# Four PSUM banks for the first projections, the memory's transposes inside the first later chunk, and both halves of x asked for in front of the table

## The chip, the cores and the metric

One core of one Trainium2 chip runs the whole kernel. The metric is device time in microseconds (us): the median of several executions. Beside it stands one profiled execution, whose trace is read here. The engines are TensorE (PE, with its weight loads as PEld), VectorE (DVE), ScalarE (ACT), GpSimd (POOL) and SyncE (SP), which issues most of the DMA transfers. In the profile L475 is the one line through which every matmul passes, L479 that of the transposes on PE, L1059 that of ACT's functions, and L1361, L1364 and L1367 are those of DVE's arithmetic helpers.

## The reference

One block of a hybrid model on 256 tokens of width 1024, all in float32. What matters here is its beginning:

```python
h = rms_norm(x, attn_norm_g)                       # 256 x 1024
(g_q, g_k, g_v, g_z, g_b, g_a, n_q, ...) = split(h @ w_in)
qkv = silu(causal_depthwise_conv(concat[g_q, g_k, g_v], 4 taps))
o_a = gated_delta_rule(l2norm(c_q), l2norm(c_k), c_v, log_decay(g_a), sigmoid(g_b))
```

Then come sparse attention with three branches, a mix of the two, cross attention to a memory `mem` of 256 rows (which has an rms norm of its own), a mixture of 32 experts with 4 per token (weights of 12 MB each), and a last norm.

## The kernel before

The engines run programs of their own and meet at semaphores; the order on each engine is written out by hand.

**Weights of the projections.** They come in chunks of 256 columns (1 MB) through `ring`, which has four slots. SP asks for chunk n when PE has done chunk n - 4 (`proj_done`). A chunk is 2 halves of 8 products on PE (two matmul instructions for each product in float32, so 32 instructions in the trace), and it fills one PSUM bank `PB[...]` of 512 columns.

**The first twelve chunks** are q, k and v of the delta rule. PE runs them in a loop of three turns of four chunks; chunk n goes to bank n % 2, and waits for `ring_in` (its weights) and for `proj_taken`, which ACT raises when it has copied a bank. ACT raises it by 2 at the very start, so that two chunks may run ahead. ACT copies a chunk from its bank to `raw` (two buffers), DVE runs the four taps of the convolution from `raw` to `cy` (two buffers, `conv_ok`), ACT takes the sigmoid of `cy`, POOL multiplies the two into `cT` (`mul_ok`). ACT's program has the copy of the next chunk behind the sigmoid of the one before.

ACT reaches its first copy only behind other work, in this order: the norm of x, the norm of the memory (which needs the load of `mem`, asked for by SP behind `rows_in` and `wba_in`), two sigmoids, the decay's exponentials, three small transfers.

**After the twelve chunks** PE transposes the normed memory (`norm_T(1)`: 16 transposes into banks 2 to 5), then TP (8 transposes into bank 6), and then begins the later chunks ("fillers", z first), which it lays between the steps of the delta rule: `fill(goal)` runs products until the count is reached, into bank n % 2. `fill(lead_goal)` is the first whole filler chunk. DVE multiplies the transposed memory by its gain (`norm_out(1, t, mT)`, `hT_n`) and copies TP's transposes to `TK`. A loop over the eight pairs of heads follows, which starts with a matmul for sums of squares; it needs POOL's squares (`sq_ok`) and `hT_n` at 8.

**The opening.** SP asks for the first half of x, then for the table `C` (identity, masks, and eps as its last column), then for the second half of x, then for gains and the first weights. ACT computes for each half t the sum of squares, then Ln and Exp, which need eps from the table. DVE scales the rows; PE transposes them with the identity of the table and, between the two halves, the rows of gains (`cols_tr`), which DVE copies to `colsA` and `colsB` ahead of the scaling of the second half. DVE writes `hT` with the gain. PE warms up before that with 12 matmuls on a tile of zeros.

**The experts.** They are a stream of 2 MB units into nine buffers; SP asks for unit n when PE has released unit n - 9 (`unit_used`), and for the first eight of them behind points of the projections (`mixed`, `proj_done`).

Of the kernel before, what the change touches and what calls it, by code (L numbers as in the profile page):

```python
# [16 lines left out]
KT = D // P  # L17
SEQ = 256
TT = SEQ // P
HEADS = 8  # L20
# [3 lines left out]
CONV = 4  # L24
# [4 lines left out]
NE = 32  # L29
# [4 lines left out]
EPS = 1e-6  # L34
# [19 lines left out]
K_CMPM = K_CMPA + TT * NCMP  # L54
K_E = K_CMPM + TT * NCMP
K_SEL = K_E + NE
K_EPS = K_SEL + NE
NK = K_EPS + 1

R_ROT, R_COS, R_SIN = 0, ROT, ROT + SEQ  # L60
NR = ROT + 2 * SEQ
# [2 lines left out]
RING = 4  # L64


def constants():

    c = np.zeros((P, NK), np.float32)
    j, i = np.meshgrid(np.arange(P), np.arange(P), indexing="ij")  # L70
    c[:, K_ID:K_ID + P] = j == i
    c[:, K_TRIU:K_TRIU + P] = j <= i
    c[:, K_STRICT:K_STRICT + P] = j < i
    c[:, K_ONES:K_ONES + P] = 1
    c[:, K_CAUSAL:K_CAUSAL + P] = np.where(i <= j, 0, NEG)
    c[:, K_IOTA:K_IOTA + P] = i % CAP
    lv = np.zeros((1, 1), np.float32)
    for t in range(TT):
        q = t * P + np.arange(P)[:, None]
        ok = np.arange(NCMP)[None] * CMP_STRIDE + CMP_LEN - 1 <= q  # L80
        c[:, K_CMPA + t * NCMP:K_CMPA + (t + 1) * NCMP] = np.where(ok, 0, NEG)
        c[:, K_CMPM + t * NCMP:K_CMPM + (t + 1) * NCMP] = ok
    c[:, K_E:K_E + NE] = np.arange(NE)
    c[:, K_SEL:K_SEL + NE] = np.arange(P)[:, None] % NE == np.arange(NE)
    c[:, K_EPS] = EPS
    r = np.zeros((ROT, NR), np.float32)
    half = ROT // 2
    for m in range(half):
        r[m + half, R_ROT + m] = -1
        r[m, R_ROT + m + half] = 1  # L90
    freq = np.exp(np.float32(-math.log(500000.0)) * np.arange(half, dtype=np.float32) * np.float32(2.0 / ROT))
    ang = np.arange(SEQ, dtype=np.float32)[None] * freq[:, None].astype(np.float32)
    r[:, R_COS:R_COS + SEQ] = np.tile(np.cos(ang), (2, 1))
    r[:, R_SIN:R_SIN + SEQ] = np.tile(np.sin(ang), (2, 1))
    return c, lv, r


def build(nc, a):
# [58 lines left out]
    lead_goal = PRODUCTS  # L157
# [13 lines left out]
    with ctx:  # L171
# [27 lines left out]
        hT = spare[:, 0:KT * SEQ].rearrange("p (a b) -> p a b", b=SEQ)  # L199
        xkT = spare[:, KT * SEQ:(KT + XH) * SEQ].rearrange("p (a b) -> p a b", b=SEQ)  # L200
        xv = spare[:, (KT + XH) * SEQ:].rearrange("p (a b) -> p a b", b=XH * DH)
        C = sb("C", [P, NK])
# [9 lines left out]
        TK = sb("TK", [P, 4, TT, HEADS])  # L212
        gates = sb("gates", [P, TT, 3 * HEADS])
        stat = sb("stat", [P, 5, 3, TT])
        small = sb("small", [P, 96])
# [19 lines left out]
        raw = E(2, 2, SEQ + CONV - 1)  # L235
# [66 lines left out]
        xqT, xoT = big[:, 24:28, :], big[:, 28:32, :]  # L302


        names = """zeros_ok gsplit x1_in rows1_in c_in rope_in rows_in x_in mem_in wba_in ab_in w2_in rt_in gbrow_in bias_in fg_in out_out
        cols_tr rinv_n xn_n tr_n hT_n
        res_mm res_ok ba_mm ba_ok ba_tr ba_sig sp_lin sp_exp gc_ok gc_exp tp_ok tp_tr pads
        proj_done proj_taken conv_ok sig_ok mul_ok
# [18 lines left out]

        ident = C[:, K_ID:K_ID + P]
        ones = C[:, K_ONES:K_ONES + P]
        eps = C[:, K_EPS:K_EPS + 1]  # L330
        one = C[:, K_ONES:K_ONES + 1]

        def gain(n):
# [70 lines left out]
        def _(sp):  # L404
            for t in range(TT):
                sp.dma_start(X[:, t, :], a["x"][0, t * P:(t + 1) * P, :]).then_inc(s[("x_in", "x1_in")[t]], 16)
                if t == 0:
                    sp.dma_start(C[:, :], a["tab"]).then_inc(s["c_in"], 16)
            gains_in(sp, ("mem_norm_g", "ffn_norm_g"), s["rows1_in"])
            sp.dma_start(rowsB[64:65, :], a["gdn_norm_g"]).then_inc(s["rows1_in"], 16)  # L410
            def unit(n):
# [61 lines left out]
        def _(pe):  # L473
# [13 lines left out]
            def norm_T(n):  # L487

                for t in range(TT):
                    turn_tile(n, t)  # L490
# [29 lines left out]
                    last = tr(PB[6][0:HEADS, j * SEQ + t * P:j * SEQ + (t + 1) * P], ba[:, t, j * HEADS:(j + 1) * HEADS])  # L520
            last.then_inc(s["ba_tr"], 1)

            def chunk(slot, nth, turn, src, tok=False, tiles=2, half=None, kt=KT):

                bank = PB[slot % 2]
                if half in (None, 0):
                    pe.wait_ge(ring_in[slot], nth)
                    pe.wait_ge(s["proj_taken"], turn)
                w = rw(slot) if kt == KT else ring[:, slot, 0:kt * SLOT].rearrange("p (k n) -> p k n", k=kt)
                for i in range(2):  # L530
                    if half is not None and i != half:
                        continue
                    for k in range(kt):
                        if tok:
                            last = mm(bank[:, i * SLOT:(i + 1) * SLOT], src[:, k, i * P:(i + 1) * P], w[:, k, :], k == 0, k == kt - 1)
                        else:
                            last = mm(bank[:, i * SEQ:(i + 1) * SEQ], w[:, k, i * P:(i + 1) * P], src[:, k, :], k == 0, k == kt - 1)
                if half in (None, 1):
                    last.then_inc(s["proj_done"], 1)
# [2 lines left out]
                chunk(n % RING, 16 * (n // RING + 1), n + 1, src, **kw)  # L542


            with pe.Fori(0, 3) as it:
                for j in range(RING):
                    chunk(j, 16 * it + 16, 4 * it + (j + 1), hT)

            norm_T(1)
            pe.wait_ge(s["tp_ok"], 1)  # L550
            for q in range(4):
                for t in range(TT):
# [5 lines left out]
            def fill(goal):  # L558

                goal = min(goal, all_goal)  # L560
                for j in range(filled[0], goal):
                    n, i, k = fillers[j // PRODUCTS], j // KT % 2, j % KT
                    if (i, k) == (0, 0):
                        pe.wait_ge(ring_in[n % RING], 16 * (n // RING + 1))
                        pe.wait_ge(s["proj_taken"], n + 1)
                        if n == N_BA:
                            pe.wait_ge(s["z_ok"], 1)
                    out = PB[n % 2][:, i * SEQ:(i + 1) * SEQ]
                    src = mT if N_XKV <= n < N_VS else oaT if n >= N_BA else hT
                    if N_XKV + 2 <= n < N_VS:  # L570
                        last = mm(out, src[:, k, i * P:(i + 1) * P], rw(n % RING)[:, k, :], k == 0, k == KT - 1)
                    else:
                        last = mm(out, rw(n % RING)[:, k, i * P:(i + 1) * P], src[:, k, :], k == 0, k == KT - 1)
                    if (i, k) == (1, KT - 1):
                        last.then_inc(s["proj_done"], 1)
                filled[0] = max(filled[0], goal)


            fill(lead_goal)
            pe.wait_ge(s["gbrow_in"], 16 * 3)  # L580
            pe.wait_ge(s["hT_n"], 8)
# [475 lines left out]
        def _(act):  # L1057
            def fn(out, in_, f=ACT.Copy, **kw):
                return act.activation(out, in_, f, **kw)  # L1059

            def norm(n, t, src, junk):

                fn(junk[:, t, :], src[:, t, :], ACT.Square, accum_out=stat[:, n, 0, t:t + 1])
                act.drain()
                if n == 0:
                    act.wait_ge(s["c_in"], 16)
                fn(stat[:, n, 1, t:t + 1], stat[:, n, 0, t:t + 1], ACT.Ln, scale=1.0 / D, bias=eps)
                act.drain()
                fn(stat[:, n, 2, t:t + 1], stat[:, n, 1, t:t + 1], ACT.Exp, scale=-0.5).then_inc(s["rinv_n"], 1)
# [38 lines left out]
            with act.Fori(0, 3) as it:  # L1108
                for j in range(RING):
                    act.wait_ge(s["proj_done"], 4 * it + (j + 1))  # L1110
                    act.wait_ge(s["conv_ok"], 4 * it + (j + 1))
                    fn(raw[:, j % 2, :, CONV - 1:], PB[j % 2].rearrange("p (a b) -> p a b", b=SEQ)).then_inc(s["proj_taken"], 1)
                    act.wait_ge(s["conv_ok"], 4 * it + (j + 3))
                    fn(csg[:, j % 2, :], cy[:, j % 2, :], ACT.Sigmoid).then_inc(s["sig_ok"], 1)
            act.preload_act_table_set("natural_log_exp_and_others")
# [241 lines left out]
        def _(dve):  # L1357
# [21 lines left out]
            def norm_out(n, t, dst):  # L1379
                gcol = {0: gain(0), 1: gain(2), 2: gain(1), 3: gain(3)}[n]  # L1380
                for j in range(2):
                    dve.wait_ge(s["tr_n"], 4 * n + 2 * t + j + 1)
                    f = slice(4 * j, 4 * j + 4)
                    tt(dst[:, f, t * P:(t + 1) * P], PB[2 + 2 * t + j].rearrange("p (a b) -> p a b", b=P), bc(gcol[:, f], P), ALU.mult).then_inc(s["hT_n"], 1)

            dve.memset(zeros, 0.0).then_inc(s["zeros_ok"], 1)
            scale_rows(0, 0, X, Xn)
            dve.wait_ge(s["cols_tr"], 1)
# [46 lines left out]
            with dve.Fori(0, 3) as it:  # L1435
                for j in range(RING):
                    dve.wait_ge(s["proj_taken"], 4 * it + (j + 3))
                    dve.wait_ge(s["mul_ok"], 4 * it + (j + 1))
                    for tap in range(CONV):
                        for i in range(2):  # L1440
                            y = cy[:, j % 2, i * SEQ:(i + 1) * SEQ]
                            x = raw[:, j % 2, i, tap:tap + SEQ]
                            w = colsA[:, bass.ds(8 * it + (tap * 24 + 2 * j + i), 1)]
                            last = ts(y, x, w, ALU.mult) if tap == 0 else stt(y, x, w, y, ALU.mult, ALU.add)
                        if tap < CONV - 1:
                            dr()
                    last.then_inc(s["conv_ok"], 1)
            for t in range(TT):
                norm_out(1, t, mT)
            dve.wait_ge(s["tp_tr"], 1)  # L1450
            dve.tensor_copy(TK[:, :, :, :].rearrange("p a b c -> p (a b c)"), PB[6][:, 0:4 * TT * HEADS])


            dr()
# [27 lines left out]
            for j in range(BL - 1):  # L1482
                n = BL - 1 - j
# [415 lines left out]
```

## Time and profile before

| what | value |
|---|---|
| time, median of 3 runs | 1492.67 us (1490.49 to 1493.09) |
| time of the profiled execution | 1490.97 us |
| its span, first to last instruction | 1489.2 us |
| PE busy | 1389.4 us, 93% of the span |
| DVE, ACT and POOL busy | 430.0, 212.5 and 69.9 us |
| granted PE clock, mean | 0.988 of full speed |
| DMA | 470.55 MB, mean 316 GB/s |

The time is the span and 1.8 us around it. Busy shares are means over stages that differ: what a change in one stage is worth is to be read from that stage and from the chain of work that ended last. A matmul's end is modelled in the records, so a busy PE isn't PE at its peak.

### The profile page before, as it was taken

The numbers are of one execution on the slowest core, as the hardware profiler recorded it, in microseconds if no ns is written. First come the engines' busy times: TensorE is split into PE (matmuls) and PEld (weight loads), VectorE is DVE, ScalarE is ACT, GpSimd is POOL, SyncE is SP. The second block draws the span as 40 slices with busy tenths as digits, with TensorE's granted clock in tenths as the row PEclk, the third lists the DMA queues.
The fourth block names the chain that finished last, engine by engine and source line by source line (L and its number), as shares of the span: only waits on it lengthen the run. The fifth ranks groups of instructions, "written<-read, shape, count | busy, mean of one in ns | idle before, by whom it ended". The sixth has DMA issues, their size and how long they took to land.

```text
span 1489.2 us, 16869 instructions
## 1 busy us (share of the span) xinstructions
PE 1389.4 (93%) x7164; PEld 775.9 (52%) x7164; DVE 430.0 (29%) x858; ACT 212.5 (14%) x441; POOL 69.9 (5%) x69
## 2 busy tenths in 40 slices
PE   8999999998889999999999898998998998989986
PEld 7887978877778884344343233332332332333322
DVE  3654750143331232212222212211221222122213
ACT  3114213222340220000000000000000000000002
POOL 1212100005200000000000000000000000000000
PEclk9999999999999999999999999999999999999999
DMA  7452333363126838999999999999999999999994
GB/s 233 134 165 89 111 124 102 104 220 129 39 86 235 344 140 333 428 428 429 428 428 429 429 429 428 430 429 429 428 429 430 428 429 429 429 429 429 429 429 190
DMA packets 91885, 470.55 MB, mean 316 GB/s; under 512 B 8187, under 2 KB 63828, under 8 KB 67236
## 3 DMA queue, kind: packets, MB, share of 16 engines
q1 hardware_dynamic: 88500, 468.02, 77.0%
q0 software_dynamic: 656, 1.27, 0.3%
q8 instruction: 57, 0.93, 0.3%
q10 hardware_dynamic: 2656, 0.19, 0.1%
q14 instruction: 16, 0.13, 0.0%
HBM read 468.39 MB, written 1.05 MB: 315 GB/s over the span
## 4 chain that ended last, share of the span: by engine, by line
PE 56%; DMA 35%; DVE 6%; ACT 1%; issue 1%; DVEq 0%; ACTq 0%; SPq 0%
PE psum L475 55%; DMA early<-in_w_gate_up 20%; DMA ring<-in_w_gate_up 8%; DMA early<-in_w_down 5%; DVE early L1361 2%; PE psum L479 2%; DVE mb L1486 1%; DMA spare<-in_w_in 1%; DVE small L1587 1%; ACT early L1059 1%; DMA early<-in_mem 0%; DVE early L1367 0%; ACT big L1059 0%; DVE small L1364 0%; DVE small L1361 0%
## 5 line engine op out<-in xcount | busy, mean ns | idle before, releaser
L475 PE MATMUL psum<-early,big 128*64 128x512 f32 (+1 forms) x2096 | 468.0, 591 | 40.7 <-DMA early<-in_w_gate_up 21.6
L475 PEld LDWEIGHTS psum<-early,big 128*64 128x64 f32 (+1 forms) x2096 | 146.8, 138 | 325.1 <-issue 242.6
L475 PE MATMUL psum<-spare,ring 128*128 128x256 f32 (+1 forms) x1152 | 250.8, 377 | 3.4 <-ACT early L1059 3.4
L475 PEld LDWEIGHTS psum<-spare,ring 128*128 128x128 f32 x1152 | 211.8, 195 | 33.7 <-ACT early L1059 3.8
L475 PE MATMUL psum<-ring,big 128*64 128x512 f32 (+1 forms) x864 | 195.2, 548 | 12.9 <-DMA ring<-in_w_gate_up 7.7
L1364 DVE TENSOR_SCALAR big<-psum 128x512 f32<-128x512 f32 x64 | 41.3, 686 | 479.8 <-PE psum L475 479.8
L1059 ACT ACTIVATE big<-psum 128x512 f32<-128x512 f32 x108 | 62.6, 596 | 777.4 <-PE psum L475 402.6
L1361 DVE TENSOR_TENSOR X<-X,psum 128x1024 f32<-128x1024 f32 (+1 forms) x72 | 80.8, 1159 | 230.8 <-PE psum L475 230.8
L475 PEld LDWEIGHTS psum<-ring,big 128*64 128x64 f32 (+1 forms) x864 | 81.9, 149 | 110.3 <-issue 78.3
L475 PE MATMUL psum<-big 128*128 128x128 f32 (+1 forms) x768 | 128.1, 395 | 1.4 <-ACT big L1059 1.4
L475 PEld LDWEIGHTS psum<-big 128*128 128x128 f32 (+1 forms) x768 | 83.8, 193 | 54.1 <-issue 52.4
L475 PE MATMUL psum<-spare,big 128*64 128x512 f32 (+1 forms) x352 | 79.7, 585 | 5.6 <-DMA spare<-in_w_down 5.1
L475 PE MATMUL psum<-early,ring 128*128 128x256 f32 x320 | 73.8, 383 | 0.0
L475 PEld LDWEIGHTS psum<-early,ring 128*128 128x128 f32 x320 | 59.9, 192 | 7.9 <-issue 0.5
L475 PEld LDWEIGHTS psum<-spare,big 128*64 128x64 f32 (+1 forms) x352 | 26.0, 139 | 53.1 <-issue 40.6
L475 PE MATMUL psum<-early 128*128 128x128 f32 (+5 forms) x350 | 50.0, 287 | 1.0 <-ACT early L1059 0.6
L475 PEld LDWEIGHTS psum<-early 128*128 128x128 f32 (+3 forms) x350 | 42.1, 177 | 14.8 <-issue 10.9
L479 PEld LDWEIGHTS psum<-C,big 128*128 128x128 f32 x240 | 29.5, 178 | 30.5 <-issue 26.2
L1059 ACT ACTIVATE early<-psum 128x512 f32<-128x512 f32 (+8 forms) x56 | 29.4, 536 | 112.3 <-PE psum L475 98.5
L1059 ACT ACTIVATE big<-big 128x512 f32<-128x512 f32 (+1 forms) x33 | 22.1, 668 | 148.7 <-DVE big L1364 148.7
L479 PE MATMUL psum<-C,big 128*128 128x128 f32 x240 | 37.6, 294 | 3.5 <-DVE big L1361 3.3
L475 PE MATMUL psum<-bspl,big 96*64 96x512 bf16 x192 | 32.6, 391 | 2.9 <-DVE big L1361 1.5
(169 smaller groups left out, 720.1 us busy)
## 6 DMA issues: line engine op xcount, KB each, us to landing
early<-in_w_gate_up SPq DMA_DIRECT2D x86, 2048.0 KB, 38.7
early<-in_w_down SPq DMA_DIRECT2D x43, 2048.0 KB, 40.2
ring<-in_w_gate_up SPq DMA_DIRECT2D x32, 2048.0 KB, 39.1
ring<-in_w_in SPq DMA_DIRECT2D x34, 1024.0 KB, 5.0
spare<-in_w_down SPq DMA_DIRECT2D x11, 2048.0 KB, 39.4
ring<-in_w_down SPq DMA_DIRECT2D x10, 2048.0 KB, 40.2
spare<-in_w_gate_up SPq DMA_DIRECT2D x10, 2048.0 KB, 37.5
ring<-in_xattn_w_kv SPq DMA_DIRECT2D x4, 1024.0 KB, 4.7
```

The source lines that it names most:

```text
L475: return pe.matmul(out, lhsT, rhs, start=start, stop=stop)
L479: return pe.transpose(out, in_, C[0:n, K_ID:K_ID + n])
L1059: return act.activation(out, in_, f, **kw)
L1361: return dve.tensor_tensor(out, a0, a1, op)
L1364: return dve.tensor_scalar(out, a0, s1, s2, op) if op2 is None else dve.tensor_scalar(out, a0, s1, s2, op, op2)
L1486: dve.stream_shuffle(rowB[(j + 1) % 2][:, :, 0:n - 1], Dc[:, :, j + 2:BL], [j + 1] * BL)
L1587: dve.tensor_reduce(smx[:, i % 2, :], dst if i < 8 else src, AX.X, ALU.max)
```

## The change

1. The twelve chunks use four banks in place of two (chunk n in bank n % 4). The first four are written out, without any wait for `proj_taken`; the loop has two turns of four, and chunk n waits for the copy of chunk n - 4.
2. The transposes of the memory move from in front of TP's transposes to the middle of the first filler chunk, behind a wait for all twelve copies. DVE's copy of `TK` moves in front of the memory's norm.
3. SP asks for both halves of x, then for the table. eps is a column of `small` that DVE writes by a memset at its start (`eps_ok`), and ACT waits for that in place of the table.

```diff
-K_EPS = K_SEL + NE
-NK = K_EPS + 1
+NK = K_SEL + NE
...
-        eps = C[:, K_EPS:K_EPS + 1]
+        eps = small[:, 95:96]
...
             for t in range(TT):
                 sp.dma_start(X[:, t, :], a["x"][0, t * P:(t + 1) * P, :]).then_inc(s[("x_in", "x1_in")[t]], 16)
-                if t == 0:
-                    sp.dma_start(C[:, :], a["tab"]).then_inc(s["c_in"], 16)
+            sp.dma_start(C[:, :], a["tab"]).then_inc(s["c_in"], 16)
...
-            def chunk(slot, nth, turn, src, tok=False, tiles=2, half=None, kt=KT):
-
-                bank = PB[slot % 2]
+            def chunk(slot, nth, turn, src, tok=False, tiles=2, half=None, kt=KT, banks=2):
+
+                bank = PB[slot % banks]
                 if half in (None, 0):
                     pe.wait_ge(ring_in[slot], nth)
-                    pe.wait_ge(s["proj_taken"], turn)
+                    if turn is not None:
+                        pe.wait_ge(s["proj_taken"], turn)
...
-            with pe.Fori(0, 3) as it:
+            for j in range(RING):
+                chunk(j, 16, None, hT, banks=RING)
+            with pe.Fori(1, 3) as it:
                 for j in range(RING):
-                    chunk(j, 16 * it + 16, 4 * it + (j + 1), hT)
-
-            norm_T(1)
+                    chunk(j, 16 * it + 16, 4 * it + (j - 1), hT, banks=RING)
+
             pe.wait_ge(s["tp_ok"], 1)
...
+            fill(lead_goal // 2)
+            pe.wait_ge(s["proj_taken"], 3 * RING + 2)
+            norm_T(1)
             fill(lead_goal)
...
-                if n == 0:
-                    act.wait_ge(s["c_in"], 16)
+                if n == t == 0:
+                    act.wait_ge(s["eps_ok"], 1)
...
-                    fn(raw[:, j % 2, :, CONV - 1:], PB[j % 2].rearrange("p (a b) -> p a b", b=SEQ)).then_inc(s["proj_taken"], 1)
+                    fn(raw[:, j % 2, :, CONV - 1:], PB[j].rearrange("p (a b) -> p a b", b=SEQ)).then_inc(s["proj_taken"], 1)
...
+            dve.memset(eps, EPS).then_inc(s["eps_ok"], 1)
             dve.memset(zeros, 0.0).then_inc(s["zeros_ok"], 1)
...
-            for t in range(TT):
-                norm_out(1, t, mT)
             dve.wait_ge(s["tp_tr"], 1)
             dve.tensor_copy(TK[:, :, :, :].rearrange("p a b c -> p (a b c)"), PB[6][:, 0:4 * TT * HEADS])
+            for t in range(TT):
+                norm_out(1, t, mT)
```

## Rows read from the trace of the kernel before

**Rows 1.** The page: the span, and the transfer rate in its 40 slices.

```profile
span 1489.2 us, 16869 instructions
...
GB/s 233 134 165 89 111 124 102 104 220 129 39 86 235 344 140 333 428 428 429 428 428 429 429 429 428 430 429 429 428 429 430 428 429 429 429 429 429 429 429 190
```

**Rows 2.** Chain that ended last, in order of time: start, length, piece.

```profile
11.45 7.25 DMA early<-in_mem
...
768.06 34.66 DMA early<-in_w_gate_up
```

**Rows 3.** Timeline of ACT: start, length, instruction, [idle before <-releaser].

```profile
36.99 0.60 ACT L1059 ACTIVATE early<-psum 128x512 f32<-128x512 f32 x1
...
53.84 0.58 ACT L1059 ACTIVATE early<-psum 128x512 f32<-128x512 f32 x1
...
59.53 0.58 ACT L1059 ACTIVATE early<-psum 128x512 f32<-128x512 f32 x1
...
107.01 0.60 ACT L1059 ACTIVATE early<-psum 128x512 f32<-128x512 f32 x1 [1.73 <-PE psum L475]
```

**Rows 4.** Timeline of PE, to 125 us.

```profile
18.09 16.19 PE L475 MATMUL psum<-spare,ring 128*128 128x256 f32 x64
37.64 69.33 PE L475 MATMUL psum<-spare,ring 128*128 128x256 f32 x320 [3.36 <-ACT early L1059]
106.81 2.50 PE L479 MATMUL psum<-C,early 128*128 128x128 f32 x24
109.24 7.17 PE L475 MATMUL psum<-spare,ring 128*128 128x256 f32 x32
116.25 1.02 PE L475 MATMUL psum<-early,C 128*128 128x512 f32 x2
```

**Rows 5.** Timeline of SP's queue, to 14 us.

```profile
1.18 0.42 SPq L408 DMA_DIRECT2D C<-in_tab  x1
1.64 0.43 SPq L406 DMA_DIRECT2D X<-in_x  x1
...
12.07 2.96 SPq L438 DMA_DIRECT2D ring<-in_w_in  x2
```

**Rows 6.** Timeline of all engines, opening.

```profile
0.87 0.27 DVE L1386 MEMSET mb<- 128x256 f32 x1 [0.87 <-PEq L1888]
...
6.75 0.29 ACT L1059 ACTIVATE stat<-stat,C 128x1 f32<-128x1 f32 x1 [1.10 <-DMA C<-in_tab]
...
8.37 1.23 PEld L479 LDWEIGHTS psum<-C,early 128*128 128x128 f32 x10
...
8.62 1.06 ACT L1059 ACTIVATE early<-X 128x1024 f32<-128x1024 f32 x1 [1.30 <-DMA X<-in_x]
...
10.04 0.22 DVE L1390 COPY colsB<-psum 128x65 f32<-128x65 f32 x1
...
10.44 0.75 DVE L1364 TENSOR_SCALAR early<-X,stat 128x1024 f32<-128x1024 f32 x1 [0.18 <-ACT stat L1059]
```

**Rows 7.** Stretches: length, busy time by engine, granted PE clock, DMA share, GB/s.

```profile
24.00:25.00 1.00, 1.00 (x6) 0.90 (x5) 0.87 (x2) 1.00 (x1) 0.00 (x0) 1.00 0.06 20
18.10:22.00 3.90, 3.90 (x11) 3.05 (x11) 0.75 (x1) 3.01 (x8) 0.00 (x0) 0.50 1.09 386
30.00:34.28 4.28, 4.28 (x20) 3.43 (x18) 2.77 (x7) 0.00 (x0) 0.00 (x0) 1.00 0.51 178
34.30:37.60 3.30, 0.00 (x0) 0.00 (x0) 0.00 (x0) 1.88 (x2) 0.00 (x0) 1.00 0.64 184
37.60:41.00 3.40, 3.36 (x16) 2.98 (x17) 2.62 (x7) 0.00 (x0) 0.00 (x0) 1.00 0.39 137
```

**Rows 8.** Timeline of all engines, 106 to 117 us.

```profile
111.44 2.48 DVE L1361 TENSOR_TENSOR early<-psum,colsA 128x512 f32<-128x512 f32 x4
...
113.83 0.22 DVE L1451 COPY TK<-psum 128x64 f32<-128x64 f32 x1
114.39 2.04 POOL L1815 TENSOR_TENSOR early<-early 128x512 f32<-128x512 f32 x2 [0.75 <-issue]
```

More of the change, by code:

```diff
@@ L84, in constants @@
     c[:, K_SEL:K_SEL + NE] = np.arange(P)[:, None] % NE == np.arange(NE)
-    c[:, K_EPS] = EPS
     r = np.zeros((ROT, NR), np.float32)
@@ L302, in build @@
         xqT, xoT = big[:, 24:28, :], big[:, 28:32, :]
-        names = """zeros_ok gsplit x1_in rows1_in c_in rope_in rows_in x_in mem_in wba_in ab_in w2_in rt_in gbrow_in bias_in fg_in out_out
+        names = """eps_ok zeros_ok gsplit x1_in rows1_in c_in rope_in rows_in x_in mem_in wba_in ab_in w2_in rt_in gbrow_in bias_in fg_in out_out
         cols_tr rinv_n xn_n tr_n hT_n
@@ L1447, in _ @@
                     last.then_inc(s["conv_ok"], 1)
+            dve.wait_ge(s["tp_tr"], 1)
+            dve.tensor_copy(TK[:, :, :, :].rearrange("p a b c -> p (a b c)"), PB[6][:, 0:4 * TT * HEADS])
             for t in range(TT):
                 norm_out(1, t, mT)
-            dve.wait_ge(s["tp_tr"], 1)
-            dve.tensor_copy(TK[:, :, :, :].rearrange("p a b c -> p (a b c)"), PB[6][:, 0:4 * TT * HEADS])
             dr()
```

## The prediction

> **What bounds the kernel now.** I read the profile from the end backwards. The slices come first [rows 1]: the transfers run at 428 to 430 GB/s in nearly every slice of 37.2 us from the seventeenth (595 us) to the last but one, while slices eleven to sixteen go up and down between 39 and 344 GB/s. So the second half is a stream of expert weights at one constant rate, and the first half is something else. The chain that ended last, in order of time [rows 2], says the same. From 768.06 us it passes from a weight transfer to TensorE (PE) and back again, beginning with a transfer of 34.66 us. Each of those loads is asked for when PE releases a buffer, and the stream became continuous only when PE had come to the experts. A microsecond gained by PE ahead of the stream therefore starts the stream a microsecond earlier, and it then moves the same bytes at the same rate: the end moves by the same microsecond. That is the rule of the sum below.
>
> Ahead of 595 us the chain is mostly PE. The reader is to look at its opening: it does not start on PE. It starts with the load of `mem` (11.45 us, 7.25 us), goes through ScalarE (ACT) and VectorE (DVE) to the ACT copy at 36.99 us [rows 3], and from there to PE, which runs 320 matmuls in one piece from 37.64 us [rows 4]. On PE's own rows the 64 matmuls of chunks 0 and 1 start at 18.09 us, last 16.19 us and end at 34.28 us. Then PE stands still for 3.36 us, for that ACT copy. It is the first `proj_taken` that chunk 2 can use, because chunks alternate between two banks and two of them are granted ahead. After it PE has no gap: 69.33 us for ten chunks, 6.93 us each, then 2.50 us of 24 transposes, 7.17 us of matmuls of the first later chunk, and the first sum of squares at 116.25 us [rows 4].
>
> **Four banks: the gap.** With four banks chunks 2 and 3 wait for their weights alone. The four first loads had all landed by then: chunks 2 and 3 were asked for between 12.07 and 15.03 us, and at 24 to 25 us the transfer rate had fallen to 20 GB/s, with nothing more asked for [rows 5, 7]. PE would start chunk 2 at 34.28 us in place of 37.64 us, and chunk 3 would end at 34.28 + 2 x 6.93 = 48.1 us. Chunk 4 needs the copy of chunk 0, still at 36.99 us: 11 us early. From there on the question is whether the copies keep up. They form a chain of their own, ACT copy, DVE convolution, ACT sigmoid, next copy. While it wasn't waiting for PE it took 59.53 - 53.84 = 5.69 us a chunk [rows 3], less than PE's 6.93 us. Twelve copies at that pace put the last one at about 36.99 + 11 x 5.69 = 99.6 us. PE ends chunk 11 at 34.28 + 69.33 = 103.6 us. PE is the later one by 4.0 us, so PE sets the last copy, as it does today at 107.01 us [rows 3]. Gain: **3.36 us**, the whole gap.
>
> Does the gap cost more than its own length? First the row: the granted clock is 1.00 ahead of the gap, in it and behind it [rows 7], and ten chunks at 6.93 us follow. So I add nothing for the clock. The Trainium skill (TensorE: Matmul & The Clock Gate, section Why this matters for your kernels) warns that an idle gap between matmul bursts sends the array back to half its clock; by that rule ending the gap would give back more than 3.36 us, and by the row it gives 3.36 us alone. The trace doesn't agree with the rule for this gap.
>
> **Transposes of the memory inside the first later chunk.** The same 16 + 8 transposes and the same 32 matmul instructions are issued by PE, in another order: 8 of TP, half of the matmuls, 16 of the memory, the other half. The sum stays 2.50 + 7.17 us. The new wait (all twelve copies taken, since the transposes write banks 2 and 3, which chunks 10 and 11 now use) is hidden: the copy of chunk 11 starts as PE ends it and takes about 0.6 us, while PE has 8 transposes and 3.6 us of matmuls to do. Without that cover it would cost some 0.6 us. Behind the waiting PE stand the memory's norm on DVE and the second half of the chunk. DVE today needs 2.48 us for that norm from 111.44 us and 0.22 us for the copy of TK [rows 8]; in the new order TK goes first, and the norm can follow the transposes, which end some 5.7 us after chunk 11 (116.25 - 106.97 = 9.28 us of work, less the second half of 3.6 us). In today's times: transposes done at 106.97 + 5.7 = 112.7, norm done at about 114.4 us, 1.8 us ahead of PE's need at 116.25 us. What is late next is GpSimd (POOL): two squares start at 114.39 us and take 2.04 us, so the first is there at 115.41 us, 0.84 us ahead of PE [rows 8]. It moves with the last copy, so the 0.84 us stays. Cost: 0.
>
> **x in front of the table.** On SP's queue today stand x0, the table, x1; ACT got the table at 6.75 and x1 at 8.62 us [rows 5, 6]. Table and half of x are of nearly equal size (1021 and 1024 floats in each of 128 partitions), so after the exchange I put x1 at 6.75 us and the table at 8.62 us. With eps written by DVE, ACT no longer waits for the table: the second norm, 1.82 us from its square (8.62 us) to the scaling of x1 (10.44 us), would be through at 8.6 us. But that scaling stands on DVE behind the copies of the gains, 10.04 + 0.22 = 10.26 us, and these need transposes, and so the identity in the table. PE loaded its first weights for them at 8.37 us; now it can't before 8.62 us, 0.25 us later. Copies end at 10.51 us, and the scaling starts at about 10.55 us in place of 10.44 us: a **loss of 0.1 us**, which passes through the norm into hT and to chunk 0. Bounds: if the table came no later than PE's need, the scaling would start at 10.30 us, a gain of 0.14 us; every microsecond by which the table comes later than 8.62 us is a microsecond lost. The memset of eps costs at most the 0.27 us of the larger memset ahead of which it stands [rows 6]; it delays the warm-up matmuls, and the wait for the table hides that. One queue entry moves past one other; the small gains behind them keep their place.
>
> **Sum.** -3.36 + 0.10 = about -3.3 us, with bounds of -3.5 and (table 0.3 us late) -3.0. The profiled execution lasted 1490.97 us, its span 1489.2 us; it would become 1487.7, span 1485.9. It lay 1.70 us under the median of 1492.67. On the median: **1489.4 us**, 0.22% less. A measurement of this kernel can tell some 0.2% from no change, 3.0 us here, so the forecast stands just beyond that bound.
>
> **Rivals.**
> (1) The table costs more, and the gain is cut: no change that can be measured. For it: PE, the gains and hT now all hang on the transfer that comes last, and `w_bn` and the small gains share the engines with it. Against it: the bytes ahead of it are the same as those ahead of x1 today. From 0.3 us later than 8.62 us the whole gain falls below 3.0 us; with 1.5 us it is 1.8 us, time 1490.9.
> (2) Slower: the chain of copies becomes the bound. The four banks let PE run ahead, but the convolutions still use two buffers of `raw` and `cy`. At 6.37 us a chunk from 36.99 us the last copy comes at 107.0 us, as today, and nothing is gained; from 6.64 us on the stage is 3 us slower, and at 7 us it ends at 114 us: time about 1499.7. Against it: 5.69 us was measured with all three engines at work, first taps slowed by POOL included, so it would take 17% more.
> (3) More is gained: the clock. PE ran at half clock (0.50) from 18.1 to 22.0 us [rows 7], and chunks 0 and 1 took 16.19 us where two at 6.93 us make 13.9. If in other executions the gap at 34 us brings such a stretch too, or if x's new order takes away the early one, 2.3 us more go (16.19 - 13.9), up to the 3.4 us of the gap once more: 1486 to 1487. Against it: the gap left the clock at 1.00, and the small matmuls ahead of 18 us stay. The Trainium skill's rule on idle gaps (TensorE: Matmul & The Clock Gate, section Why this matters for your kernels) would have it so.
>
> **How the numbers follow.** Chances: forecast 0.72, (1) 0.13, (2) 0.05, (3) 0.10. Within the forecast the three runs shown scatter over 2.6 us, so medians of two kernels differ by about 1 us for no reason, and I give the forecast's own time 1488 to 1491; some six in ten of it lie beyond 3.0 us. Faster: 0.72 x 0.62 + 0.10 = 0.55. Slower: 0.05, less what of (2) stays small, 0.04. Same: the rest, 0.41. The range, 1486.5 to 1492.0, takes in most of (1) and the near half of (3), and leaves out (2).
>
> **What the profile after would show.** PE: chunks 0 to 11 in one piece of about 85.5 us from 18.2 us, no gap at 34 us, its end at 103.7 us. ACT: copies from 37.0 us, 5.7 us apart, up to about the eighth, then 6.9 us apart behind PE. DVE: the scaling of x1 at about 10.55 us. The sum of squares at 113 us, and the first DMA piece of the chain near 764.8 us. I am wrong in the gap if chunk 4 or 5 waits for a copy, in the order of x if the scaling starts later than 10.9 us, and in the rule of the sum if 113 us holds and the end doesn't move by as much.

## The result: about 9.9 us less, three times the forecast

| kernel | time, median | runs | ratio to before, 95% interval |
|---|---|---|---|
| before | 1491.58 us (1490.26 to 1493.27) | 6 | 1 |
| changed | 1481.68 us (1476.86 to 1482.73) | 6 | 0.9935 (0.992 to 0.995) |

The forecast was 1489.4 us with a range from 1486.5 us. The direction was right, and the size was far outside the range. The profiled execution of the changed kernel lasted 1482.73 us, its span 1480.8 us, at a mean granted clock of 0.992 where the one of before had 0.988.

TensorE's timeline in the changed kernel, the rows that answer to [rows 4]:

```profile
17.99 84.32 PE L472 MATMUL psum<-spare,ring 128*128 128x256 f32 x384
102.23 0.66 PE L476 MATMUL psum<-C,early 8*128 8x8 f32 x8
102.83 3.72 PE L472 MATMUL psum<-spare,ring 128*128 128x256 f32 x16
106.38 1.91 PE L476 MATMUL psum<-C,early 128*128 128x128 f32 x16
108.13 3.62 PE L472 MATMUL psum<-spare,ring 128*128 128x256 f32 x16
111.59 1.02 PE L472 MATMUL psum<-early,C 128*128 128x512 f32 x2
```

The twelve chunks are one piece, without a gap. They end at 102.31 us, where before ended them at 106.97 us: 4.66 us earlier, and the sum of squares at 111.59 us is earlier by the same 4.66 us. Of that, 3.36 us is the gap and 0.10 us the earlier start. The other 1.20 us is speed: 384 matmuls in 84.32 us, where before needed 16.19 + 69.33 = 85.52 us. The granted clock goes with it: from 18.1 to 22.0 us it was 0.69 here and 0.50 in before [rows 7].

ACT's timeline of the changed kernel, copies of chunks 0, 3, 4, 9 and 11, for [rows 3]:

```profile
37.04 0.60 ACT L1061 ACTIVATE early<-psum 128x512 f32<-128x512 f32 x1
...
53.89 0.58 ACT L1061 ACTIVATE early<-psum 128x512 f32<-128x512 f32 x1
...
59.57 0.58 ACT L1061 ACTIVATE early<-psum 128x512 f32<-128x512 f32 x1
...
88.53 0.60 ACT L1061 ACTIVATE early<-psum 128x512 f32<-128x512 f32 x1 [0.37 <-PE psum L472]
...
102.34 0.60 ACT L1061 ACTIVATE early<-psum 128x512 f32<-128x512 f32 x1 [1.73 <-PE psum L472]
```

The copies run 5.4 to 5.8 us apart from 37.04 us, and the tenth is the first to wait for PE again (the forecast said about the ninth). PE sets the last one, as forecast.

The timeline of all engines behind the chunks, for [rows 8]:

```profile
106.76 0.22 DVE L1452 COPY TK<-psum 128x64 f32<-128x64 f32 x1
...
107.02 2.48 DVE L1363 TENSOR_TENSOR early<-psum,colsA 128x512 f32<-128x512 f32 x4
...
109.73 2.04 POOL L1818 TENSOR_TENSOR early<-early 128x512 f32<-128x512 f32 x2 [0.75 <-issue]
```

The memory's norm ends at 109.5 us and POOL's first square at 110.75 us; PE comes for both at 111.59 us. The split transposes cost nothing, and the 0.84 us of slack on POOL is still there.

So 3.7 us of the profiled gain lies behind this stage. The chain of work that ended last shows where. First two pieces of before, then the two that answer to them in the changed kernel (start, length):

```profile
210.47 24.51 PE psum L475 x298
...
234.98 0.87 PE psum L479 x8
```

```profile
205.45 21.44 PE psum L472 x298
...
759.23 35.00 DMA early<-in_w_gate_up
```

These 298 matmuls follow PE's wait for the end of DVE's triangular solve. They took 24.51 us in before and 21.44 us in the changed kernel. The stretches of both kernels at that place (length, busy time by engine, granted clock, DMA) give the reason, before first:

```profile
210.50:217.00 6.50, 6.50 (x75) 5.54 (x76) 0.00 (x0) 1.18 (x2) 3.61 (x6) 0.50 0.01 3
```

```profile
205.50:212.00 6.50, 6.50 (x179) 5.67 (x180) 1.28 (x2) 1.76 (x3) 3.59 (x6) 1.00 0.02 6
```

The granted clock was at its lower level (1.2 GHz, 0.50) in one and at the upper in the other: 75 matmul records against 179 in the same 6.5 us. By 759.23 us, where the weight stream sets the pace (768.06 in [rows 2]), the lead is 8.83 us. That first transfer took 35.00 us against 34.66 us in [rows 2], and the spans differ by 8.4 us at the end.

### The profile page after: what moved, and what is told of

Same layout as the page of the kernel before. It is cut to its first block, busy times and chain, and to the rows that moved or that the text cites. A ratio compares the mean times of both kernels' runs of the same rounds, so it can differ in the third digit from the quotient of the medians.

```text
span 1480.8 us, 16864 instructions
## 1 busy us (share of the span) xinstructions
PE 1383.1 (93%) x7164; PEld 770.0 (52%) x7164; DVE 435.3 (29%) x859; ACT 212.0 (14%) x441; POOL 69.9 (5%) x69
## 4 chain that ended last, share of the span: by engine, by line
PE 58%; DMA 34%; DVE 6%; ACT 1%; issue 1%; DVEq 0%; ACTq 0%
PE psum L472 56%; DMA early<-in_w_gate_up 21%; DMA ring<-in_w_gate_up 8%; DMA early<-in_w_down 5%; DVE early L1363 2%; PE psum L476 2%; DVE mb L1489 1%; DVE small L1590 1%; DVE early L1369 0%; ACT big L1061 0%; DVE small L1366 0%; ACT early L1061 0%; DVE small L1363 0%; DVE big L1363 0%; DVE X L1363 0%
## 5 line engine op out<-in xcount | busy, mean ns | idle before, releaser
L472 PE MATMUL psum<-spare,ring 128*128 128x256 f32 (+1 forms) x1152 | 245.9, 371 | 0.0
L472 PEld LDWEIGHTS psum<-spare,ring 128*128 128x128 f32 x1152 | 207.7, 192 | 29.2 <-issue 3.7
L1818 POOL TENSOR_TENSOR early<-early 128x512 f32 (+2 forms) x23 | 30.9, 1344 | 106.7 <-ACT early L1061 87.8
```

The source lines that it names most:

```text
L472: return pe.matmul(out, lhsT, rhs, start=start, stop=stop)
L1818: return pool.tensor_tensor(out, a0, a1, op)
```

## Experiments

Times are medians beside runs of before on the same chip. A half-clock stretch is one in which TensorE's granted clock was 0.50. "Needless" matmuls write a free bank and nobody reads it. The four kernels of the first set had 29 runs of before as their measure (1491.82 us).

**e1: four banks and moved transposes, with x, table and eps as in before.**

> The four banks and the moved transposes alone; x, table and eps in the order of before. Measured so far: before 1491.6, changed kernel 1481.7 us. Theory A (the gap is worth its 3.4 us, and the other 6 us are half-clock stretches of TensorE that the changed kernel has fewer of): 1482 to 1487, with a mean granted clock above 0.988 and times that follow the clock from run to run. Rival B (the other 6 us come from the order of x and the table): 1488.2. Rival C (they come from work of the banks' own stage that became shorter, whatever the clock): 1481.5, since the order of x alone cost 0.4 us in the opening.

Measured: 1482.51 us (1480.48 to 1487.33), ratio 0.9943 (0.9924 to 0.9962). Rival B is out: the banks and the moved transposes bring nearly all of it without the order of x. In its trace the twelve chunks are one piece of 85.32 us. Rival C lies inside the interval, so the time doesn't exclude it. The traces below do: at the full clock the twelve chunks take 13.98 us (e7) and 69.33 us (first trace), 83.31 us in all, in before, and 83.05 us in the changed kernel (e16). The runs follow the clock: 1480.5 to 1481.6 us at 0.994 to 0.995, 1483.5 to 1487.3 us at 0.988 to 0.991.

**e2: the order of x, table and eps alone.**

> The order of x, table and eps alone; two banks and the transposes as before. Theory A: the first chunk starts within 0.3 us of before, the gap stays at 3.4 us less or more by that much, and the time is 1488 to 1492, lower only by as much as half-clock stretches are missing. Rival B: 1485 to 1486. Rival C: 1491.6 to 1492.0.

Measured: 1489.20 us, ratio 0.9986 (0.9975 to 0.9998): small, and less than B asked for. Its trace has a gap of 4.17 us, not 3.36, with a half-clock stretch of 3.4 us behind it, and ten chunks in 71.02 us.

**e3: the changed kernel with the gap put back.**

```diff
             for j in range(RING):
-                chunk(j, 16, None, hT, banks=RING)
+                chunk(j, 16, 3 if j == 2 else None, hT, banks=RING)
```

> The changed kernel with the gap alone put back: chunk 2 waits for the first copy, chunks 3 to 11 as in the changed kernel. TensorE stands still from about 34 to 37.6 us again and everything behind it comes 3.4 us later. If the gap is worth its length and nothing else: 1485.1. Theory A: 3.4 us plus or minus the half-clock stretches that come or go with the new times, 1483 to 1490; the span less half of the half-clock time should be 3.4 us more than in the changed kernel. Rivals B and C: 1485.1, with the clock as in the changed kernel.

Measured: 1489.94 us, ratio 0.999 (0.9979 to 1.0002). One wait gives back about 8 of the 9.9 us. The moved transposes and the order of x are still in this kernel, so little of the gain is theirs. It is no gap of 3.4 us at the price of its length either, and its trace says why (timeline of PE, then the stretch behind the gap):

```profile
16.95 13.98 PE L472 MATMUL psum<-spare,ring 128*128 128x256 f32 x64
37.81 71.35 PE L472 MATMUL psum<-spare,ring 128*128 128x256 f32 x320 [6.88 <-ACT early L1061]
```

```profile
35.20:41.80 6.60, 3.99 (x10) 3.22 (x11) 3.27 (x8) 1.88 (x2) 0.00 (x0) 0.50 0.04 11
```

The first two chunks ran at the full clock and were done in 13.98 us, at 30.93 us. The copy still came at 37 us. The gap was 6.88 us long, the clock fell, and ten chunks took 71.35 us.

**e4: before, with PE kept busy in front of the end of the solve.**

```diff
-            pe.wait_ge(s["tc_ok"], 1)
             pe.wait_ge(s["kv_ok"], 2)
+            warm(5, bank=3)
+            pe.wait_ge(s["tc_ok"], 1)
```

> The kernel before, with five needless matmuls of 256 columns (about 2.2 us) on TensorE in front of its wait for the end of the solve, where it stands still for 2.5 us at 208 us today. Their results are never read. Theory A: the granted clock stays at full behind this wait, the 298 matmuls after it take 21.4 us in place of 24.5, and the time falls by about 3 us to 1488.5. Rivals B and C: the wait is set by VectorE, so nothing changes, 1491.6.

Measured: 1488.43 us, ratio 0.9984 (0.9974 to 0.9995). The piece in the chain and the stretch behind the wait:

```profile
212.09 21.44 PE psum L475 x298
```

```profile
212.20:218.70 6.50, 6.50 (x179) 5.67 (x178) 1.34 (x2) 1.76 (x3) 3.53 (x6) 1.00 0.02 5
```

Needless work made the kernel faster: the clock stayed up, and 24.51 us became 21.44 us, as in the changed kernel.

**e5: before, with PE kept busy in the gap.** The first four chunks are written out, and `warm(8, bank=2)` stands in front of chunk 2.

> The kernel before, with eight needless matmuls of 256 columns (3.5 us at the full clock) on TensorE between chunk 1 and chunk 2, so that it doesn't stand still while it waits for the first copy; their results are never read, the first four chunks are written out, and no wait is taken away. Theory A (the gap costs its length and, in most executions, a half-clock stretch behind it): the gap itself stays, the clock stays at full at 34 to 42 us, and the ten chunks behind it take 69.3 us in every execution; the median falls by 1 to 2.5 us to 1489.3 to 1490.8. Rival (the gap costs its length alone, and the rest of the change's gain comes from the waits behind 200 us): no fall, 1491.8.

Measured: 1487.53 us beside 1490.60, ratio 0.9988 (0.9975 to 1.0001). The medians are 3.1 us apart, where theory A had 1 to 2.5; the interval touches 1, so the time alone doesn't prove it. One trace shows the mechanism (PE, then the stretch behind the gap):

```profile
32.56 3.62 PE L475 MATMUL psum<-C 128*128 128x256 f32 x16
37.56 69.31 PE L475 MATMUL psum<-spare,ring 128*128 128x256 f32 x320 [1.38 <-ACT early L1063]
```

```profile
37.60:44.00 6.40, 6.40 (x30) 5.65 (x31) 4.34 (x10) 1.12 (x2) 1.27 (x1) 1.00 0.00 1
```

PE still waits for the copy, the clock is 1.00 behind it, and ten chunks take 69.31 us.

**e6: the changed kernel, kept busy in five later waits.** `warm(n)` in front of the waits for `tc_ok`, `cs_ok`, and `pn_ok` 1, 2 and 9 (the last three in `turned`, where the wait for `pn_ok` also moves behind the others and one for `ct_ok` is added).

> The changed kernel, with needless matmuls of 256 columns in five of TensorE's later waits: 4 in front of the end of the solve (204 us), 6 in front of the softmax of the compressed scores (346 us), 6 and 4 in front of the first two turned probabilities (361 and 371 us), 7 in front of the memory's probabilities (508 us). Results never read. Theory A: the half-clock stretches at 348, 365 and 512 us go, mean granted clock 0.995 or more, and the time falls by 2 to 6 us to 1476 to 1480. Rival (those waits are set by VectorE and ScalarE, and the half clock behind them costs nothing that sets the end): 1481.7, or up to 1 us more.

Measured: 1478.57 us (1475.49 to 1480.70), ratio 0.9924 (0.9908 to 0.9941), mean clock of its runs 0.996. Its median is the lowest here, although it does more work on PE; its interval overlaps that of the changed kernel (0.992 to 0.995).

**e7, e8, e13 to e16: both kernels again, for further traces**, and **e10**, the changed kernel timed again.

> The kernel before, unchanged, for a second trace of it. Theory A: chunks 0 and 1 end earlier than 34.28 us, the gap is longer than 3.36 us, and a half-clock stretch lies behind it, so that the twelfth chunk ends at 108 us or later where the first trace has 106.97. Rival: the gap of 3.4 us and the full clock behind it as in the first trace.

> The changed kernel, unchanged, for a second trace. Theory A: no gap and no half-clock stretch between 24 and 200 us, the twelfth chunk ends at 101 to 103.5 us; behind the wait for the solve the clock falls in some executions and not in others. Rival: the clock never falls at the solve in the changed kernel, as in its first trace.

> The changed kernel unchanged, on the chip and in the rounds of the other three, as their measure. Both theories: 1480 to 1484, with runs near 1486 and near 1477, higher ones at the lower mean clock.

> The kernel before, unchanged, third trace. Theory A: the end of the twelfth chunk lies between 107 us (a half-clock stretch ahead of a short gap) and 109.2 us (a long gap with the stretch behind it), and the clock falls at the wait for the solve near 210 us. If the rarer falls of the changed kernel there are chance, some of the traces of before don't show one.

> As the third trace of before: twelfth chunk at 107 to 109.2 us, the clock falls at the solve; a trace without that fall would speak for chance.

> The changed kernel, unchanged, fourth trace in all. Theory A: the twelfth chunk ends at 100 to 103.2 us, as there is no gap; the clock falls at the solve (204 us) in about half of the traces.

> As the trace before it: twelfth chunk at 100 to 103.2 us, a fall at the solve in about half of the traces.

Measured: e10 1481.52 us (1479.95 to 1485.57), ratio 0.9944 (0.9927 to 0.9961). Single times: before 1493.29, 1491.04 and 1492.21 us; changed 1486.18, 1482.92 and 1478.60 us. The traces in us, with the first of each kernel:

| trace | chunks 0, 1 end | gap | ten chunks | twelfth ends | 298 matmuls behind the solve | span |
|---|---|---|---|---|---|---|
| before | 34.28 | 3.36 | 69.33 | 106.97 | 24.51 | 1489.2 |
| e7 | 31.15 | 6.38 | 71.65 | 109.17 | 24.62 | 1491.5 |
| e13 | 32.59 | 5.34 | 72.00 | 109.93 | 23.01 | 1489.2 |
| e14 | 33.29 | 4.24 | 71.02 | 108.54 | 24.47 | 1490.4 |
| changed | | 0 | | 102.31 | 21.44 | 1480.8 |
| e8 | | 0 | | 102.99 | 24.65 | 1484.3 |
| e10 | | 0 | | 102.53 | 21.44 | 1479.7 |
| e15 | | 0 | | 102.87 | 22.99 | 1481.1 |
| e16 | | 0 | | 100.05 | 21.44 | 1476.7 |

e13 missed its expectation: its twelfth chunk ends at 109.93 us, later than 109.2. The others lie where they were expected. The first trace of before is the odd one of its four. PE and the stretches around the gap in e7:

```profile
17.17 13.98 PE L475 MATMUL psum<-spare,ring 128*128 128x256 f32 x64
37.52 71.65 PE L475 MATMUL psum<-spare,ring 128*128 128x256 f32 x320 [6.38 <-ACT early L1059]
```

```profile
18.00:30.00 12.00, 12.00 (x57) 10.55 (x57) 5.12 (x13) 7.96 (x17) 0.00 (x0) 1.00 0.78 265
31.20:35.00 3.80, 0.00 (x0) 0.00 (x0) 1.53 (x4) 0.00 (x0) 0.00 (x0) 1.00 0.74 226
35.20:42.00 6.80, 4.47 (x11) 3.54 (x12) 3.35 (x8) 2.16 (x3) 0.00 (x0) 0.52 0.07 22
```

Here no half-clock stretch slowed chunks 0 and 1; PE stood still from 31.15 us; the clock was still up until 35 us and then at half until 42 us. In the changed kernel's e16 nothing fell ahead of 200 us, and the twelve chunks took 83.05 us from 17.00 us.

**e9, e11, e12: more waits kept busy.** e9 is before with the needless work of e5 and e6 together; e11 is e1 with that of e6; e12 is the changed kernel with the four in front of the solve alone.

> The kernel before with needless matmuls both in the gap (eight, first four chunks written out) and in the five later waits of the changed kernel's filled version; results never read. What is then left between this kernel and the filled changed kernel (1478.6) is the length of the gap at the full clock and the order of x. Theory A: with chunks 0 and 1 at full clock the gap is some 6.4 us long, less what the ba matmuls lose, so this kernel is 4.5 to 6 us above the filled one, 1483 to 1484.5, and 7 us or more below before. Rival (the gap is worth 3.4 us): 1482.0.

> Four banks and moved transposes without the new order of x, with needless matmuls in the five later waits. Theory A (the order of x is worth about 0.25 us where openings ran at the same clock): 1478.5 to 1479.5, equal to the filled changed kernel within the noise. Rival B (the order of x is worth 2 us or more): 1480.5 or more.

> The changed kernel with needless matmuls in front of the end of the solve alone (four). Theory A: in those executions in which the clock fell there (one of two traces) 3.1 us and what follows go; median 1479.5 to 1481.5, no run above 1483. Rival: 1481.7, as the changed kernel.

Measured, beside 1490.27 us: e9 1486.05 us, ratio 0.9974 (0.9962 to 0.9986); e11 1478.85 us, 0.992 (0.9904 to 0.9936); e12 1481.76 us, 0.9943 (0.9925 to 0.996), with runs up to 1485.63. e9 against e6 is 7.5 us, more than both theories said, and e9 is only 4.2 us below before, where theory A had 7 or more. Their traces show what it is made of: in both the clock is up from 24 us to the weight stream, and between them stand the gap and the order of x. Chunks 2 to 11 of e9, the twelve chunks of e6, and the first piece of the weight stream in the chain of each, e9 first:

```profile
37.60 69.30 PE L475 MATMUL psum<-spare,ring 128*128 128x256 f32 x320
16.92 83.05 PE L472 MATMUL psum<-spare,ring 128*128 128x256 f32 x384
```

```profile
760.19 34.85 DMA early<-in_w_gate_up
752.57 34.69 DMA early<-in_w_gate_up
```

The twelfth chunk ends at 106.90 us in e9 and at 99.97 us in e6, 6.93 us earlier, and the stream starts 7.62 us earlier. e11 equals e6 within the noise, so the order of x is worth little. Its trace is of the longest of its six runs (1486.77 us): in spite of the needless matmuls the clock was at 0.51 from 342 to 349 us. e12 was a miss: the 298 matmuls took 21.44 us in its trace, but its median didn't move; other falls, at 340, 364, 374 and 514 us, stayed.

## Why the prediction was wrong

**The term that was mis-sized: "Gain: 3.36 us, the whole gap", with "So I add nothing for the clock".** Its mechanism was right: the stall goes, nothing takes its place, and the chunks run through. Its size was read off one execution as if the gap were a fixed thing. Its end is fixed: ACT's copy, which hangs on the load of `mem` and came at 36.7 to 37.3 us in every trace. Its beginning isn't: chunks 0 and 1 take 13.98 us at the full clock and took 16.19 us behind the early half-clock stretch. That stretch was in [rows 7], and the prediction even worked out its price (16.19 less 13.9), but gave it to a rival and didn't ask what it does to the gap. It took 2.2 us out of the gap; without it, as in e7, PE is done earlier and waits longer (e7 also began chunk 0 0.92 us earlier). And behind the longer gaps (4.24 to 6.38 us in three of four traces of before, 6.88 us in e3) the clock fell, so the ten chunks took 71.0 to 72.0 us. On the mean of the traces the twelfth chunk ends 6.5 us earlier in the changed kernel (102.15 against 108.65 us). Of these 4.83 us are the gap. Another 1.63 us are slower chunks: chunks 0 and 1 and the ten behind the gap took 15.07 + 71.00 us in before, the twelve 84.44 us in the changed kernel. Chunk 0 began 0.05 us later in before. So the term of 3.36 us measured 6.5 us on the mean, and 6.9 us between e9 and e6.

The Trainium skill's rule on idle gaps between matmul bursts (TensorE: Matmul & The Clock Gate, section Why this matters for your kernels) was weighed and set aside on one row, the full clock behind the gap. By that rule the gap costs more than its length; three further traces of before agree with it, with half the clock behind the gap (0.52 from 35.2 to 42.0 us in e7). The first trace is the exception, with 1.00.

The prediction carried the 1.70 us between the profiled execution and the median as a constant offset. In that execution this stage ended 1.6 to 3.0 us earlier than in the other three traces of before. Its time alone couldn't tell so: e13 has the same span of 1489.2 us, and its stage ended 3.0 us later.

**The second missing term: the waits behind 200 us.** The forecast said that everything later comes earlier by the same amount. The 298 matmuls behind the solve took 24.15 us on the mean of four traces of before and 22.39 us of five of the changed kernel: 1.76 us more. All four traces of before have the lower clock there; of the changed kernel two of five have it. Why less often isn't settled. The length of the wait alone doesn't decide it, since it was about 2.15 us in all five. It may still matter: of the traces without needless matmuls at this wait, all six with 2.5 us (before's four, e1 and e5) have the lower clock behind it, and four of the seven with 2.15 us (the changed kernel's five, e2 and e3). That is too few to tell from chance. Together with the 6.5 us and a pause of 0.37 us told below, these 1.76 us make 8.6 us; that much of the difference of the mean spans (1490.1 less 1480.5 = 9.6 us) has a place. The other 0.9 us isn't shown; the falls between 340 and 560 us are the likely place, three a trace on the mean in the changed kernel against nearly four in before.

**The order of x: a loss of 0.1 us forecast, none found.** In the profiled execution the opening looks like the forecast or worse (weights for the first transposes, and the scaling of x1, for [rows 6]):

```profile
9.09 1.23 PEld L476 LDWEIGHTS psum<-C,early 128*128 128x128 f32 x10
...
10.75 0.22 DVE L1393 COPY colsB<-psum 128x65 f32<-128x65 f32 x1
10.88 0.74 DVE L1366 TENSOR_SCALAR early<-X,stat 128x1024 f32<-128x1024 f32 x1
```

But here the warm-up matmuls held PE until the transposes began at 9.30 us. In e16 they were done earlier, and PE did wait for the table (timeline, opening):

```profile
8.64 1.26 PE L476 MATMUL psum<-C,early 128*128 128x128 f32 x10 [0.47 <-DMA C<-in_tab]
...
10.27 0.74 DVE L1366 TENSOR_SCALAR early<-X,stat 128x1024 f32<-128x1024 f32 x1
```

The table came at 8.6 us, as forecast, yet the transposes start only 0.05 us later than the 8.59 us of before's first trace, and the scaling starts right behind the copies: 10.27 us against 10.44 us. The forecast had counted from the weight load at 8.37 us, but the transposes behind that load began only at 8.59 us, when the warm-up was done. Over all traces the scaling starts at 10.42 to 10.91 us in before and at 9.97 to 11.08 us in the changed kernel, so the scatter hides either sign.

**Rivals.** (1) and (2) did not come: the table cost nothing that can be seen, and the copies kept their pace of 5.7 us. (3) named the cause and its parts, the stretch behind the gap and the early one; it got 0.10 and was priced at 1486 to 1487 us, since it was added once to a gap of 3.36 us. **The rule of the sum** held: 4.66 us at the chunks is 4.66 us at the sum of squares, and 8.83 us at the start of the weight stream is 8.4 us at the end.

## What to carry to other kernels

A stall has two ends; ask what sets each of them, and price it with both at full speed, since work that is slow ahead of a stall hides in it and makes it look cheap. Look at TensorE's granted clock behind every wait, in more than one execution before a stall is priced. Where a wait can't be removed, needless matmuls in it can pay: e4 did more work in less time. They need not: e12's median didn't move.

## What the runs showed of the hardware

The clock fell while PE was busy too. In e9 PE was busy for 6.81 of 7.10 us, first with matmuls of 40 columns, at 0.52. Its last waits ahead of that were 0.47 and 0.38 us long. In e16 the same matmuls ran at 1.00. What makes the difference the runs don't show. The stretch in e9:

```profile
15.20:22.30 7.10, 6.81 (x24) 5.56 (x24) 0.97 (x2) 3.62 (x10) 0.00 (x0) 0.52 1.07 397
```

In before the solve on DVE has one pause of 0.44 us for which the trace shows no releaser; the same instruction in the changed kernel follows without it. Before first, then the changed kernel (timeline of DVE):

```profile
199.05 0.37 DVE L1486 STREAM_SHUFFLE mb<-early 128x176 f32<-128x176 f32 x1
199.86 0.36 DVE L1361 TENSOR_TENSOR early<-early 128x192 f32<-128x192 f32 x1 [0.44 <-issue]
```

```profile
194.40 0.37 DVE L1489 STREAM_SHUFFLE mb<-early 128x176 f32<-128x176 f32 x1
194.84 0.36 DVE L1363 TENSOR_TENSOR early<-early 128x192 f32<-128x192 f32 x1
```

From shuffle to product it is 0.81 us against 0.44 us, 0.37 us more. PE's idle wait for the solve fits it: 2.49 to 2.53 us in before's four traces, in e1 and in e5; 2.13 to 2.17 us in the changed kernel's five, in e2 and in e3. The pause is in all nine traces of kernels with the table between the halves of x, and in none of the nine with the new order. So it goes with the order of x, which puts one more instruction into DVE's program; the cause wasn't looked into.
